# Where VectorE and ScalarE do the gate rests and the top-k selection inside an attention unit

### Which function is being tuned?

```python
for l in range(DEPTH):                                   # 2 layers
    hn = rms_norm(h, attn_norm[l])
    z = split_in(hn @ w_in[l])
    o_a = nsa_mixer(...)    # compressed keys, selected blocks and window, gated
    o_b = fox_mixer(...)    # forgetting attention
    o_c = dsa_mixer(...)    # each query attends to its top 64 keys by an indexer score
    o_d = banded_attention(...)    # sliding window with sinks
    merged = 0
    for i, o in enumerate((o_a, o_b, o_c, o_d)):
        gate = sigmoid(hn @ w_gate[l, i])
        merged = merged + gate * (o @ w_branch[l, i])
    h = h + merged @ w_out[l]
    h = h + hier_moe(rms_norm(h, ffn_norm[l]), ...)       # 8 groups of 8 experts, top 2
return rms_norm(h, final_norm)
```

### Which lines change?

The unit loop of ScalarE and that of VectorE are reordered. The combination is cut into the factors (reciprocal of the sums, gate) and the rest of it, which waits for the product with the values. Behind the next unit's maximum and the factors, and ahead of the combination, VectorE now does one rest of a piece (units 2, 4, 6, 8) and a quarter of the selection (units 0, 1, 2, 3, 5, 7; two quarters in unit 9); the other rest of the item stays behind the combination. Before, half the selection and the rests of an item (for units 1 and 2 one piece each, for 3, 5 and 7 both) lay behind the combination. ScalarE rounds one piece ahead of the next unit's exponentials and the other at the unit's end, in units 2, 4, 6 and 8.

```diff
-TOPK_AT = {0: (0, 0), 4: (0, 1), 6: (1, 0), 8: (1, 1)}
+TOPK_AT = {0: [(0, 0)], 1: [(0, 1)], 2: [(0, 2)], 3: [(0, 3)], 5: [(1, 0)], 7: [(1, 1)], 9: [(1, 2), (1, 3)]}
+ROUND_AT = {2: 4, 4: 5, 6: 6, 8: 7}
...
 def gate_units(n):                      # ScalarE; gate_rest of VectorE alike
-    if not t and i not in (1, 3):
+    if not t and i in (0, 2):
         due.append(NZ + i + 1)
...
                     # ScalarE, loop over units u
+                    if u in ROUND_AT:
+                        round_piece(2 * (NZ + ROUND_AT[u]))
                     if u + 1 < NU:
                         exps(u + 1)
                     if u != 2:
                         gate_units(1)
-                    if u in (1, 2):
-                        round_piece(2 * (NZ + 4) + u - 1)
...
-                    round_due()
+                    if u in ROUND_AT:
+                        round_piece(2 * (NZ + ROUND_AT[u]) + 1)
...
-                def topk(t, half):
+                def topk(t, part):
                     w = P * (t + 1)
                     a = sel[:, t, 0:w]
-                    for _ in range(TOPK // 16):
+                    for _ in range(TOPK // 32):
                         link(dve.max(m8, a))
                         link(dve.match_replace(a, m8, a, TAKEN))
-                    if not half:
+                    if part < 3:
                         return
...
-                def combine(u):
+                def factors(u):
                     m_, t = UNITS[u]
                     dve.wait_ge(S["exp"], H * (u + 1))
...
+                def combine(u):
+                    m_, t = UNITS[u]
                     dve.wait_ge(S["pv"], u + 1)
...
                     # VectorE, loop over units u
                     if u + 1 < NU:
                         softmax_in(u + 1)
...
+                    factors(u)
+                    if u in ROUND_AT:
+                        rest_of_piece(2 * (NZ + ROUND_AT[u]))
+                    for part in TOPK_AT.get(u, []):
+                        topk(*part)
                     combine(u)
...
-                    if u in TOPK_AT:
-                        topk(*TOPK_AT[u])
-                    if u in (1, 2):
-                        rest_of_piece(2 * (NZ + 4) + u - 1)
-                    if u != 2:
-                        gate_rest(1)
+                    if u in ROUND_AT:
+                        rest_of_piece(2 * (NZ + ROUND_AT[u]) + 1)
```

### What does the profiler show before the change?

One profiled execution on the slowest core, in us unless ns is written; L12 is line 12 of the kernel. 1 busy time (PEld: TensorE's weight loads), 2 busy tenths in 40 slices (PEclk: granted clock), 3 DMA queues, 4 the chain that ended last, 5 costly groups with the idle time before them and its releaser, 6 DMA issues.

```text
span 1549.5 us, 16641 instructions
## 1 busy us (share of the span) xinstructions
PE 1420.7 (92%) x6370; PEld 715.7 (46%) x6370; DVE 542.1 (35%) x1012; ACT 422.7 (27%) x821; POOL 11.7 (1%) x22
## 2 busy tenths in 40 slices
PE   7999989899988988998999999898999889899887
PEld 6977775732222222222289777656222222222222
DVE  4746567731111111111257556577111111111112
ACT  4654533221111111111246444332111111111111
POOL 0100000000000000000001000000000000000000
PEclk9999999899999999999999999998999999999999
DMA  7545234799999999999945443547999999999994
GB/s 228 196 166 172 104 107 171 300 386 421 421 420 421 418 421 420 421 422 420 392 136 178 160 156 109 182 178 290 398 420 421 421 420 420 421 420 421 421 421 197
DMA packets 107945, 488.82 MB, mean 315 GB/s; under 512 B 14593, under 2 KB 35153, under 8 KB 58706
## 3 DMA queue, kind: packets, MB, share of 16 engines
q1 hardware_dynamic: 107858, 487.65, 78.8%
HBM read 486.57 MB, written 1.05 MB: 315 GB/s over the span
## 4 chain that ended last, share of the span: by engine, by line
PE 42%; SPq 40%; DVE 6%; DMA 6%; ACT 3%; issue 2%; ACTq 0%; DVEq 0%
SPq L616 26%; SPq L621 13%; PE psA L701 9%; PE psA L1061 8%; PE psG L701 7%; PE psG L910 4%; DMA ew<-in_moe_w_up 4%; PE psT L1094 3%; PE psG L962 3%; DMA ring<-in_w_in 2%; PE psG L1107 2%; DVE a_lo L1487 2%; PE psO L891 1%; PE psT L864 1%; ACT a_hi L1176 1%
## 5 line engine op out<-in xcount | busy, mean ns | idle before, releaser
L1061 PE MATMUL psA<-ew,xe 128*32 128x512 f32 x2048 | 474.7, 622 | 68.1 <-DMA ew<-in_moe_w_up 59.6
L1061 PEld LDWEIGHTS psA<-ew,xe 128*32 128x32 f32 x2048 | 138.6, 114 | 401.2 <-issue 397.2
L1094 PE MATMUL psT<-ew,ptb 128*32 128x512 f32 x1024 | 232.1, 595 | 2.5 <-ACT ptb L1368 2.5
L1925 DVE SCALAR_TENSOR_TENSOR ptb<-ptb,psA 64x256 f32<-64x256 f32 x64 | 26.8, 418 | 484.8 <-ACT ptb L1362 484.8
L1362 ACT ACTIVATE ptb<-psA 64x256 f32<-64x256 f32 x64 | 24.2, 378 | 439.6 <-PE psA L1061 439.6
L1937 DVE COPY ysb<-psT 64x512 f32<-64x512 f32 x64 | 44.0, 688 | 273.6 <-PE psT L1094 273.6
L1487 DVE TENSOR_TENSOR a_lo<-ring,a_hi 128x2048 fp32r<-128x2048 f32 (+2 forms) x56 | 120.1, 2165 | 55.7 <-ACT a_hi L1176 55.3
L1094 PEld LDWEIGHTS psT<-ew,ptb 128*32 128x32 f32 x1024 | 54.0, 109 | 164.5 <-issue 161.2
L1107 PE MATMUL psG<-ysb,share 128*128 128x512 f32 x256 | 125.8, 616 | 2.9 <-DVE ysb L1937 2.9
L1378 ACT ACTIVATE ysb<-psT 64x512 f32<-64x512 f32 x64 | 37.8, 591 | 314.1 <-PE psT L1094 314.1
L1176 ACT ACTIVATE a_hi<-ring 128x2048 fp32r<-128x2048 f32 (+2 forms) x56 | 100.1, 1809 | 27.2 <-DMA ring<-in_w_in 19.2
(11 more groups left out here) (287 smaller groups left out, 1287.7 us busy)
## 6 DMA issues: line engine op xcount, KB each, us to landing
ew<-in_moe_w_gate SPq DMA_DIRECT2D x128, 1024.0 KB, 26.1
ew<-in_moe_w_up SPq DMA_DIRECT2D x128, 1024.0 KB, 26.7
ew<-in_moe_w_down SPq DMA_DIRECT2D x128, 1024.0 KB, 26.7
ring<-in_w_gate SPq DMA_DIRECT2D x32, 1024.0 KB, 5.3
ring<-in_w_in SPq DMA_DIRECT2D x20, 884.0 KB, 4.8
ring<-in_w_branch SPq DMA_DIRECT2D x8, 1024.0 KB, 4.9
ring<-in_w_out SPq DMA_DIRECT2D x8, 1024.0 KB, 10.7
ring<-in_nsa_w_k SPq DMA_DIRECT2D x4, 1024.0 KB, 5.2
```

Source lines behind the costliest of these rows:

```text
L1061: m = pe.matmul(psA[lo:lo + CAP, :], xe[:, h, x, c, :], w[x][:, :, c, :], start=(c == 0), stop=(c == KC - 1))
L1094: m = pe.matmul(psY[lo:lo + CAP, f, :], hidT[:, h, j, CAP * x:CAP * (x + 1)], w[x][:, j, 512 * f:512 * f + 512], start=(j == 0), stop=(j = ...
```

### How fast was the old version?

| | before |
|---|---|
| median of 3 runs | 1549.13 us (1546.93 to 1553.86) |
| profiled execution | 1551.31 us, span 1549.5 us |
| TensorE busy in the span | 1420.7 us (92%) |
| VectorE busy | 542.1 us (35%) |
| ScalarE busy | 422.7 us (27%) |
| mean HBM rate | 315 GB/s |

### What happened to the run time?

Faster: a run takes 1.6% less time than it did.

| | before | after |
|---|---|---|
| median | 1549.27 us (1546.93 to 1553.86, 4 runs) | 1524.47 us (1523.75 to 1525.46, 4 runs) |
| profiled execution | 1551.31 us, span 1549.5 us | 1523.75 us, span 1522.0 us |
| ratio, 95% interval | 1 | 0.9837 (0.9813 to 0.9860) |

The account below looks back on a forecast made before the run. The prediction took TensorE to set the pace in the attention units; 14 us of waits and about 2 us a layer from the clock made 18 us saved. It forecast 1531 us, between 1523 and 1541.

Parts of the forecast that it names:

- TensorE sets the pace here and its holes are the price: In each layer's twelve attention units TensorE sets the pace, losing 8.4 and 9.5 us in a few holes.
- the holes come from VectorE's order: Two rests or half a selection between a unit's combination and the next maximum cause TensorE's 8.4 and 9.5 us of waits.
- ScalarE's early rounding is a risk, 41 us in the worst case: Roundings ahead of exponentials waiting 5.13 us for a piece in all eight rounding units add 41 us, giving about 1572 us.
- 14 of the 18 us of waits go: In the attention units of both layers, say 14 of 18 us of TensorE's waits vanish, as a unit has room for one rest.
- The work of the third unit did stay tight: The third attention unit was expected to stay tight, although a unit has room for one rest; no separate size given.
- the clock gives back 2 us a layer: Behind the attention holes, a faster granted clock returns about 2 us a layer, more than one gate product's 1.5 us.
- the gain reaches the end: The 18 us carries through: DMA engines are 0.97 busy from 260 to 740 us, so the expert stream only starts earlier.

### Why was the prediction right on the time, and wrong on the cause and on a term?

**The main cause.** The kernel took 24.8 us less (26.97 us in the attention stretches of the two traces) because TensorE no longer ran dry between attention units: 15.9 us of its idle time went, and with the holes 11.1 us of slow matmuls behind them. What closed the holes is two things of similar weight. Moving the rests and their roundings to units 2, 4, 6 and 8 and cutting the selection into quarters, with every old order kept (all work behind the combination, both roundings behind the exponentials), shortened the first layer's stretch from 107.30 to 100.12 us, 7.2 of the 12.8 us. The two orders on top brought it to 94.50, 5.6 us more. They work as a pair: ScalarE's order alone gave 2.5 of the 5.6, VectorE's alone cost 6.7:

| first layer's stretch, us | ScalarE rounds late | ScalarE rounds the first piece ahead of the exponentials |
|---|---|---|
| VectorE's work all behind the combination | 100.12 | 97.66 |
| one rest and the selection ahead of it | 106.80 | 94.50 |

A rest and the selection ahead of the combination with a late rounding cost 6.7 us; with the early one they give 3.2.

**That TensorE sets the pace here and its holes are the price: right.** Between the marks idle time was 8.4 us in either layer and fell to 0.46.

**That the holes come from VectorE's order: too narrow.** The prediction put the gain to the work that VectorE does ahead of its wait for the product with the values. Taking that side away and nothing else lost 3.2 of 12.8 us in the first layer. The step failed because it read one chain, two rests in a row ahead of a maximum, as the pattern of all holes. The first hole, 2.65 us, was a rest in unit 1 that waited for a piece of weights still in flight: with that piece's item alone rounded and rested in units 1 and 2 again, the chain had 5.19 us of DMA, the rounding, the rest and the mask, and 3.8 us a layer were lost. The prediction counted this hole in its waits but gave it the cause of the others, though the DMA step stood in the rows it read.

**That ScalarE's early rounding is a risk, 41 us in the worst case: it did not come, and the gain of this order was not in the sum.** The order is half of the pair above. None of its roundings waited for a transfer in either layer; the timeline of ScalarE after notes no idle time ahead of any, here in the second and third of its units:

```profile
162.49 0.60 ACT L1151 ACTIVATE ptb<-psT 128x512 f32<-128x512 f32 x1 [1.98 <-PE psT L865]
162.99 1.91 ACT L1177 ACTIVATE a_hi<-ring 128x2048 fp32r<-128x2048 f32 x1
...
180.43 1.90 ACT L1177 ACTIVATE a_hi<-ring 128x2048 fp32r<-128x2048 f32 x1
```

It runs for the most part while ScalarE would wait for the next maximum: with the rounding moved back, ScalarE stood idle 1.34 us there in the third unit and 0.88 in the fifth. With this rounding alone moved back behind the exponentials the kernel returned to 0.9961 of the time before.

**That 14 of the 18 us of waits go: nearly right.** Between the marks there were 16.8, as the window read for the second layer runs on past the attention units, and 15.9 went. The work of the third unit did stay tight, as forecast, but the wait of TensorE behind it is only 0.5 us.

**That the clock gives back 2 us a layer: the term that was mis-sized.** Matmuls got 4.87 and 6.20 us shorter. The prediction took the term from one gate product, 1.5 us, but there are three holes a layer, and behind each several operations run slow. In the first layer of before the granted clock was 0.79, 0.85 and 0.83 over the stretches behind the holes, and 1.00 in one with no hole ahead of it:

```profile
154.48:162.57 8.09, 8.09 (x32) 6.42 (x32) 4.50 (x7) 4.67 (x12) 0.00 (x0) 0.79 0.35 134
172.35:183.98 11.63, 10.15 (x55) 8.60 (x55) 4.86 (x22) 5.28 (x21) 0.00 (x0) 0.85 0.37 135
214.37:222.28 7.91, 7.91 (x34) 6.78 (x35) 4.93 (x15) 3.45 (x12) 0.00 (x0) 0.83 0.00 0
186.20:192.35 6.15, 6.15 (x31) 4.80 (x29) 5.80 (x9) 3.28 (x8) 0.00 (x0) 1.00 0.26 70
```

Length times the missing share of the clock is 1.7, 1.7 and 1.3 us, together 4.8 by this estimate: nearly all of the 4.87.

The Trainium skill says of this, in "TensorE: Matmul & The Clock Gate", section "What's actually happening", that "the default state is throttled, and activity releases the throttle". The trace agrees: behind holes 0.79 to 0.85, without them 1.00.

**That the gain reaches the end: right.** The expert weights were asked for 13.23 us earlier in the first layer and 26.14 us earlier in the second, and the DMA engines are 0.97 busy from there on.

**The time.** The sum came out at 1531 us for 1524.5 measured: the clock's term was 7.1 us short and the waits' 1.9, and the medians gave 2.2 us less than the attention stretches. There is luck in the hit: 1524.5 lies 1.5 us inside the fast end of the range (1523 to 1541), and the full 27.0 us of the stretches would have given 1522.3, just outside.

**What stays open.** The split of the 7.2 us between the units of the rests and the selection's quarters and units: with the selection alone put back 4.25 us a layer were lost, with the rests' and roundings' units and orders put back 11.1 and 9.2, so the parts overlap. Moving the last three items one unit earlier cost 2.0 us in the first layer and 4.9 in the second; which of the units matters most was not settled; TensorE's idle time was the same 2.32 us in both layers, and the clock made the difference. ScalarE's order alone put into the kernel before was not tried.

### What carries over to other kernels?

Fill an engine's wait with work whose inputs are already made: a rest and a share of the selection put ahead of a wait gained 3.2 us a layer only with the rounding moved ahead as well, and without it cost 6.7. When TensorE is the pace, price each hole by what runs behind it too, and count the holes: here 15.9 us of idle time stood for 27 us. Look at each hole's own chain before naming one cause for all; here one was a transfer in flight, the others serial work ahead of a maximum.

### What did the runs show of the hardware?

The values between 0.50 and 1.00 in the windows are means. Behind the first hole of the kernel before, the clock was 0.50 (1.2 GHz) from 156.5 to 158.5 us and 1.00 (2.4 GHz) from 160.5 to 172.35 us; the 0.79 of the whole stretch averages over both levels.

Short holes left the clock alone. With both orders put back and the units kept, 3.83 us of idle time over twelve units, none of the listed waits over 1.0 us, went with a granted clock of 1.00. A hole of 2.65 us, with the fifth gate's item rounded and rested in units 1 and 2 again, was followed by a gate product of 7.12 us instead of 5.5. In between the outcome varies: with the last three items one unit earlier TensorE waited 1.40 us for the copy of the compressed values in both layers. In the first the eight small matmuls behind it took 0.62 us and the clock stayed at 1.00; in the second they took 1.03, and the layer was 2.95 us longer.

With ScalarE's order put back, a gate product waited 2.68 us for a rest in the third unit's work. Sixteen small matmuls behind it ran at a granted clock of 0.50 and took 3.60 us; they take 1.93 at 1.00.
